# Expert stage of a two-block model: tokens picked in plain f32, first item fixed to the first expert, sum kept by rows

## The diff under test

The tokens are kept once, in f32, and gathered by plain f32 products; ScalarE takes the high part of the gathered tile and VectorE subtracts for the low one. The router too is multiplied in plain f32. The first item is always expert 0, so its loads and its pick don't wait for the plan. The residual is turned into rows before the loop; the second gate, spread over all partitions as a row, is multiplied into the weighed rows; the result rows are scattered as rows and added there. The final norm runs along rows. `EARLY` is 2 units split ahead of an item, in the place of five (`AHEAD`).

```diff
+        EARLY = 2
+        LONG += [1024] * EARLY
+        TOK = G[:, 0:2048].rearrange("p (a n) -> p a n", a=2)
+        XT = C[:, :, :].rearrange("p (a x) t -> p a (x t)", a=2)
...
@@ sync: loads
-            sp.wait_ge(plan_ready, 1)
             units = expert(0)
             for n in range(RAW):
                 load(MOE + n, units[n])
+            sp.wait_ge(plan_ready, 1)
...
@@ tensor
-            def gather(tok):
+            def gather():
                 for k in range(KT):
                     for a in range(2):
-                        last = mm(GP[:, k, :], tok[:, a, k * 128:(k + 1) * 128], sel[:, a, :], start=a == 0, stop=a == 1,
-                                  skip_group_check=True)
+                        last = f32(GP[:, k, :], TOK[:, a, k * 128:(k + 1) * 128], sel[:, a, :].bitcast(F32), a == 0, a == 1)
                 last.then_inc(pe_to_act, 1)
-            def scatter(r):
-                for d in range(4):
-                    for y in (Yhi, Ylo):
-                        at = (4 * r + d) * 128
-                        last = mm(ACC[:, 4 + d, :], y[:, at:at + 128], selT[:, :], start=y is Yhi, stop=y is Ylo,
-                                  skip_group_check=True)
+            def scatter(a):
+                for y in (Yhi, Ylo):
+                    for c in range(2):
+                        last = mm(ACC4[:, 2 + c, :], selT[:, a * 128:(a + 1) * 128], y[:, c * 512:(c + 1) * 512],
+                                  start=y is Yhi, stop=y is Ylo, skip_group_check=True)
                 last.then_inc(pe_to_dve, 1)
...
             def item(i):
-                pe.wait_ge(act_to_pe, heard.next("act_to_pe"))
...
                         if g == NG - 1:
-                            pe.wait_ge(act_to_pe, heard.next("act_to_pe"))
-                            gather(TOKlo)
+                            pe.wait_ge(dve_to_pe, heard.next("dve_to_pe"))
                         pe.wait_ge(dve_to_pe, heard.next("dve_to_pe"))
...
             for k in range(KT):
-                pe.wait_ge(dve_to_pe, heard.next("dve_to_pe"))
-                for i, h in enumerate((Hhi, Hlo)):
-                    last = f32(W[0:NE, 3, 0:T], rt[:, k, :], h[:, k, :].bitcast(F32), k == 0 and i == 0, k == KT - 1 and i == 1)
+                pe.wait_ge(act_to_pe, heard.next("act_to_pe"))
+                last = f32(W[0:NE, 3, 0:T], rt[:, k, :], TT[:, k, :], k == 0, k == KT - 1)
...
+            for c in range(2):
+                last = f32(W[:, 1 + c, :], ones[:, :], diagonal[:, 4 * c:4 * c + 4, :].rearrange("p k n -> p (k n)"))
+            last.then_inc(gate_spread, 1)
...
@@ scalar
-                upto(FFU + 2)
-                act.wait_ge(pe_to_act, heard.next("pe_to_act"))
-                A_(Hlo[:, :, 0:128], GP, ACT.Copy).then_inc(act_to_pe, 1)
-                upto(FFU + AHEAD)
+                upto(FFU + EARLY)
...
@@ vector
+            def low_rows():
+                dve.wait_ge(act_to_dve, heard.next("act_to_dve"))
+                V.tensor_tensor(Hlo[:, :, 0:128], GP, Hhi[:, :, 0:128].bitcast(F32), ALU.subtract).then_inc(dve_to_pe, 1)
...
             def weigh_rows():
-                link(V.tensor_scalar(Y, YP, now[:, 4:5], None, ALU.mult))
+                link(V.scalar_tensor_tensor(Y, YP, now[:, 4:5], gate_row, ALU.mult, ALU.mult))
...
-            def add_tiles(r):
+            def add_rows(a):
                 dve.wait_ge(pe_to_dve, heard.next("pe_to_dve"))
-                for d in range(4 * r, 4 * r + 4):
-                    ins = V.scalar_tensor_tensor(X[:, d, :], ACC[:, 4 + d % 4, :], MOD[:, 1, 40 + d, 0:1], X[:, d, :],
-                                                 ALU.mult, ALU.add)
-                return ins
+                return V.tensor_tensor(XT[:, a, :], XT[:, a, :], ACC4[:, 2:4, :].rearrange("p c n -> p (c n)"), ALU.add)
...
                 upto(FFU)
+                low_rows()
                 low(NG - 1)
-                upto(FFU + AHEAD)
+                upto(FFU + EARLY)
...
+            select(0)
+            tell("dve_to_pe")
...
+            link(V.memset(active[:, 0:1], 1.0))
...
@@ vector, after the loop
-            for d in range(KT):
-                dve.wait_ge(scattered, d // 4 + 1)
-                o = ACC[:, 4 + d, :] if d < 4 else W[:, (d - 4) // 2, d % 2 * T:d % 2 * T + T]
-                V.scalar_tensor_tensor(X[:, d, :], o, MOD[:, 1, 40 + d, 0:1], X[:, d, :], ALU.mult, ALU.add
-                                       ).then_inc(x_final, 1)
...
+            for c in range(2):
+                dve.wait_ge(scattered, c + 1)
+                for a in range(2):
+                    part = XT[:, a, c * 512:(c + 1) * 512]
+                    V.tensor_tensor(part, part, (ACC4[:, 2 + a, :], W[:, a, :])[c], ALU.add).then_inc(tokens_final, 1)
...
+            for a in range(2):
+                for c in range(2):
+                    cols2 = slice(c * 512, c * 512 + 512)
+                    V.scalar_tensor_tensor(OUT[:, a, cols2], XT[:, a, cols2], small[:, 10 + a:11 + a], gain_row[:, cols2],
+                                           ALU.mult, ALU.mult).then_inc(out_ready, 1)
```

More of the change, by code:

```diff
@@ L54 @@
 PER = {
-    ("pe", "items"): {"act_to_pe": 3, "dve_to_pe": 16},
-    ("act", "items"): {"pe_to_act": 9, "dve_to_act": 1},
-    ("dve", "items"): {"pe_to_dve": 2, "act_to_dve": 13, "dve_done": 3},
+    ("pe", "items"): {"act_to_pe": 1, "dve_to_pe": 17},
+    ("act", "items"): {"pe_to_act": 8, "dve_to_act": 1},
+    ("dve", "items"): {"pe_to_dve": 2, "act_to_dve": 14, "dve_done": 3},
 }
@@ L275, in program @@
                              "params_taken", "c_turned", "c_copied"))
-        rows_weighed, rows_high, rows_split, scattered, x_final, x_summed, x_scaled, out_turned, out_copied = (
-            sem(n) for n in ("rows_weighed", "rows_high", "rows_split", "scattered", "x_final", "x_summed", "x_scaled",
-                             "out_turned", "out_copied"))
+        rows_weighed, rows_high, rows_split, scattered, tokens_final, tokens_squared, mean_ready, root_ready, out_ready = (
+            sem(n) for n in ("rows_weighed", "rows_high", "rows_split", "scattered", "tokens_final", "tokens_squared",
+                             "mean_ready", "root_ready", "out_ready"))
+        gain_in, gate_diagonal, gate_spread, gate_kept, x_rows, x_kept = (
+            sem(n) for n in ("gain_in", "gate_diagonal", "gate_spread", "gate_kept", "x_rows", "x_kept"))
         dev_ready, conv_scaled, ret_scaled, tail_high, tail_split = (
@@ L443, in program @@
         YP = ACC[:, 0:4, :].rearrange("p k t -> p (k t)")
-        TOKhi, TOKlo = (g[:, :, :].rearrange("p (a x) t -> p a (x t)", a=2) for g in (Ghi, Glo))
+        TOK = G[:, 0:2048].rearrange("p (a n) -> p a n", a=2)
+        XT = C[:, :, :].rearrange("p (a x) t -> p a (x t)", a=2)
+        OUT = S[:, 0:2048].rearrange("p (a n) -> p a n", a=2)
+        gate_row, gain_row = S[:, 2048:3072], S[:, 3072:4096]
         GP = ACC[:, 4:8, :].rearrange("p k (x t) -> p (k x) t", x=2)
@@ L555, in _, with expert, planned @@
                     stream(inst + "out", [cols(A["w_out_2"][l], n * 128, 128) for n in range(KT)])
-            sp.wait_ge(plan_ready, 1)
-            def expert(q):
-                e = sp.value_load(plan[0:1, bass.ds(q + 16, 1)], min_val=0, max_val=NE - 1)
+            def expert(e):
                 return item_units(*(lay(A[k].rearrange("o e k n -> (o e) k n"), e)
                                     for k in ("moe_w_gate_2", "moe_w_up_2", "moe_w_down_2")))
+            def planned(q):
+                return sp.value_load(plan[0:1, bass.ds(q + 16, 1)], min_val=0, max_val=NE - 1)
             units = expert(0)
@@ L565, in _ @@
                 load(MOE + n, units[n])
+            sp.wait_ge(plan_ready, 1)
             n_items = sp.value_load(plan[0:1, 40:41], min_val=1, max_val=ITEMS)
             with sp.Fori(0, n_items) as i:
-                units = expert(i)
+                units = expert(planned(i))
                 for n in range(RAW, FFU):
                     load(MOE + n, units[n], i)
-                units = expert(i + 1)
+                units = expert(planned(i + 1))
                 for n in range(RAW):
                     load(MOE + FFU + n, units[n], i)
[L574 to L579, removed]
+            for a in range(2):
+                for c in range(2):
+                    sp.wait_ge(out_ready, 2 * a + c + 1)
+                    cols2 = slice(c * 512, c * 512 + 512)
+                    sp.dma_start(out[0, a * 128:(a + 1) * 128, cols2], OUT[:, a, cols2]).then_inc(stored, 16)
             sp.wait_ge(stored, 64)
@@ L621, in _ @@
                     pool.dma_start(S[:, 2816:5376], kept[l]).then_inc(kept_in, 16)
+            pool.wait_ge(weight_used, start["x1out"] + 1)
+            nc.gpsimd.tensor_tensor(diagonal[:, :, :], ident[:, :].unsqueeze(1).broadcast_to([128, KT, 128]),
+                                    MOD[:, 1, 40:48, 0:1].broadcast_to([128, KT, 128]), ALU.mult).then_inc(gate_diagonal, 1)
```

(133 more changed lines are left out.)

36 lines of the change are left out of this document (18 added, 18 removed).

## The program it belongs to

```python
def swiglu_2(h, w_gate, w_up, w_down):
    return (jax.nn.silu(h @ w_gate) * (h @ w_up)) @ w_down

def moe_swiglu(h, router, w_gate, w_up, w_down):
    bsz, n, d = h.shape
    t = h.reshape(-1, d)
    logits = (t @ router).astype(jnp.float32)
    top_val, top_idx = lax.top_k(logits, TOP_K)
    top_w = jax.nn.softmax(top_val, axis=-1)
    combine = jnp.sum(jax.nn.one_hot(top_idx, N_EXPERTS, dtype=jnp.float32) * top_w[..., None], axis=1).astype(h.dtype)
    out = jnp.zeros_like(t)
    for e in range(N_EXPERTS):
        out = out + combine[:, e:e + 1] * swiglu_2(t, w_gate[e], w_up[e], w_down[e])
    return out.reshape(bsz, n, d)
...
# d = 1024, hidden width 2816, f32; last layer of second_block
        x = x + g2 * channel_mixer(rmsnorm(x, norm2_g[layer]) * (1 + sc2) + sh2, layer, ...)
    return rmsnorm(x, final_g)
```

## Where the time went without the edit

| what | value |
|---|---|
| median of 3 executions (lowest to highest) | 3153.09 us (3149.59 to 3156.07) |
| the profiled execution: own time, span | 3147.45 us, 3145.6 us |
| TensorE busy | 3013.0 us (96%) |
| VectorE busy | 2230.4 us (71%) |
| ScalarE busy | 1765.3 us (56%) |
| loop of items in the profile | about 2324 to 3123 us, 8 items |
| granted TensorE clock 2300 to 2350 us, 2350 to 2400 us | 0.80, 1.00 |
| mean DMA rate 2500 to 2600 us | 347 GB/s, busy share 0.95 |

### One profiled run, no edit

How to read it: one execution, slowest core, us unless ns; L and a number is a source line. 1 busy time by engine, 2 the same in 40 slices (tenths; PEclk the granted TensorE clock), 3 DMA queues, 4 the chain that set the end, 5 groups by cost and what they waited for, 6 DMA issues and landing times.

```text
span 3145.6 us, 51259 instructions
## 1 busy us (share of the span) xinstructions
PE 3013.0 (96%) x18945; PEld 2644.4 (84%) x18945; DVE 2230.4 (71%) x3148; ACT 1765.3 (56%) x2450; POOL 36.9 (1%) x73
## 2 busy tenths in 40 slices
PE   8999999899989999989999999899989999999998
PEld 7988788799979987987979888787968888888887
DVE  6667664666776666666666675566568998889887
ACT  4446543444653446455444443455457787778886
POOL 2000000000000000000000000000000000000000
PEclk9999999999999999999999999999989999999999
DMA  8854555786438644634768565444459999999997
GB/s 245 271 177 134 160 162 185 222 274 183 150 111 274 185 127 143 169 100 135 217 219 254 175 202 153 127 115 127 121 203 327 382 342 344 333 346 374 338 347 276
DMA packets 662934, 686.63 MB, mean 218 GB/s; under 512 B 22670, under 2 KB 518001, under 8 KB 661440
## 3 DMA queue, kind: packets, MB, share of 16 engines
q1 hardware_dynamic: 658432, 665.06, 66.0%
q0 software_dynamic: 4144, 18.74, 1.7%
q10 hardware_dynamic: 144, 0.07, 0.0%
HBM read 680.10 MB, written 3.67 MB: 217 GB/s over the span
## 4 chain that ended last, share of the span: by engine, by line
PE 83%; DVE 9%; ACT 4%; issue 3%; DMA 1%; DVEq 1%; SPq 0%; ACTq 0%
PE W L636 30%; PE ACC L636 19%; PE W L719 15%; PE W L720 7%; PE W L629 5%; PE ACC L629 3%; DVE wlo L1690 2%; PE ACC L1058 1%; ACT whi L1261 1%; DVE TT L1716 1%; DVE R L1709 1%; DVE HB L1712 1%; DVE wlo L2126 1%; DVEq L1677 1%; PE W L1076 1%
## 5 line engine op out<-in xcount | busy, mean ns | idle before, releaser
L1690 DVE TENSOR_TENSOR wlo<-raw,whi 128x1024 fp32r<-128x1024 f32 (+3 forms) x684 | 768.5, 1143 | 420.4 <-ACT whi L1261 419.1
L719 PE MATMUL W<-HB,whi 128*128 128x512 f32 x2112 | 763.9, 404 | 25.5 <-DVE HB L1712 14.9
L1261 ACT ACTIVATE whi<-raw 128x1024 fp32r<-128x1024 f32 (+3 forms) x684 | 658.0, 984 | 64.5 <-DMA raw<-in_ffn_w_in 36.2
L2126 DVE TENSOR_TENSOR wlo<-raw,whi 128x1024 fp32r<-128x1024 f32 x528 | 616.1, 1219 | 70.5 <-ACT whi L1564 63.4
L1564 ACT ACTIVATE whi<-raw 128x1024 fp32r<-128x1024 f32 x528 | 547.1, 1060 | 93.8 <-PE W L636 34.2
L720 PE MATMUL W<-HB,wlo 128*128 128x256 f32 x2112 | 596.5, 282 | 0.0
L636 PE MATMUL W<-HB,whi 128*128 128x256 f32 x2640 | 495.3, 290 | 22.4 <-DVE HB L1712 16.4
L719 PEld LDWEIGHTS W<-HB,whi 128*128 128x128 f32 x2112 | 400.5, 190 | 134.7 <-issue 21.0
L636 PE MATMUL W<-whi,HB 128*128 128x512 f32 (+1 forms) x1664 | 479.9, 373 | 2.7 <-DVE wlo L2126 1.5
L636 PEld LDWEIGHTS W<-HB,whi 128*128 128x128 f32 x2640 | 418.8, 195 | 33.4 <-issue 20.7
L720 PEld LDWEIGHTS W<-HB,wlo 128*128 128x128 f32 x2112 | 403.5, 191 | 0.0
(11 more groups left out here) (418 smaller groups left out, 3967.2 us busy)
## 6 DMA issues: line engine op xcount, KB each, us to landing
raw<-in_moe_w_gate SPq DMA_DIRECT2D x183, 512.0 KB, 5.6
raw<-in_moe_w_up SPq DMA_DIRECT2D x180, 512.0 KB, 5.6
raw<-in_ffn_w_in SPq DMA_DIRECT2D x176, 512.0 KB, 4.0
raw<-in_moe_w_down SPq DMA_DIRECT2D x176, 512.0 KB, 5.6
raw<-in_w_in SPq DMA_DIRECT2D x105, 512.0 KB, 4.1
raw<-in_ffn_w_out SPq DMA_DIRECT2D x88, 512.0 KB, 3.6
scratch<-in_w_mod SPq DMA_DIRECT2D x54, 512.0 KB, 7.0
raw<-in_mix_w_in SPq DMA_DIRECT2D x48, 512.0 KB, 3.8
```

The costliest lines, as they stand in the source:

```text
L719: mm(o, wh[:, w], HB[:, k, :], start=k == 0, stop=False, skip_group_check=True)
L1261: A_(whi[:, g % SPLIT, 0:LONG[g]], raw[:, g % RAW, 0:LONG[g]], ACT.Copy).then_inc(weight_high, 1)
L1690: V.tensor_tensor(wlo[:, g % RAW, 0:LONG[g]], raw[:, g % RAW, 0:LONG[g]], whi[:, g % SPLIT, 0:LONG[g]].bitcast(F32), ALU.subtract).then_in ...
L2126: V.tensor_tensor(wlo[:, g % RAW, :], raw[:, g % RAW, :], whi[:, g % SPLIT, :].bitcast(F32), ALU.subtract).then_inc(weight_split, 1)
```

## Expected

The prediction took the loop to be bound by TensorE at 99.4 us an item, VectorE following closely. From 3153 us it subtracted 8 (start) and 9 (end) and added 5 (loop): 3141 us, range 3126 to 3156.

## On the chip

The kernel now needs 0.98% less time.

The median fell from 3154.58 us to 3121.96 us (3119.73 to 3124.60), ratio 0.9902, interval 0.989 to 0.9914. The profiled execution took 3124.6 us with a span of 3122.8 us, 22.8 us under the span before.

The account below looks back on a forecast made before the run.

Parts of the forecast that it names:

- the shorter router, the early pick and the single gather: Routing before the loop: fewer router products, a pick not waiting for the plan, one gather for two; 8 us gained.
- some 4.2 were forecast: Before the loop: the router's products halve from sixteen to eight, from 8.74 us to about 4.5.
- some 5 were forecast: Before the loop: the first pick no longer waits for the plan, some 5 us of small VectorE steps.
- the gather at about 7 us: Before the loop: one plain gather costs as much as both did together, about 7 us at the low clock.
- The gate's spread over the partitions: Before the loop: spreading the gate takes back 1 to 2 us of the gain.
- the single gather in the loop: Inside an item: two gathers of 1.74 us become one of about 3.6 us, so nothing is won.
- the norm along rows and for fewer splits ahead of the exit: At the end: adds, row squares and four scalings replace the longer chain, fewer splits precede the exit; 9 us gained.
- the term of 5 us that the prediction added for the loop: In the eight items: two units split ahead, not five; TensorE waits 0.5 to 1 us more each, about 5 us.
- the 12 us forecast: Whole kernel: 8 us gained before the loop and 9 at the end, 5 lost in it; 3153 to 3141 us.
- The strongest way to a slower kernel: In the items: unhidden weight loads and lost lead cost 3 us each, 24 in all, about 3160 us; slower: chance 0.15.

Follow-up runs that it names:

- a second one: The changed kernel as it is, measured again beside the kernel before on one chip: 3126.27 us against 3152.99, ratio 0.9915 (0.9901 to 0.993).

## Afterwards

### Why the prediction was right in its direction and wrong in its size

**The main cause.** The kernel became faster because the two serial stretches around the loop became shorter: 13.4 us ahead of it (40.8 to 27.5 us from the last projection to the first item, rounded) and 10.1 us behind it (23.1 to 13.0). The items themselves gave 2.0 us of 798, about half of it at the start of the first one, where TensorE was granted 0.91 over the first 19.6 us after the change and 0.87 over the first 20.6 before. That is 25.5 us; the medians differed by 32.6 us in the first comparison and by 26.7 us in a second one.

**Right: the start, with its size too small.** The prediction gave 8 us for the shorter router, the early pick and the single gather. The router's products went from 8.74 to 3.63 us, 5.1 where some 4.2 were forecast. From the counts to the clearing products in front of the gather the chain went from 8.0 to 2.3 us, 5.6 where some 5 were forecast; with the pick of the first item put back behind the plan alone, the stretch took 33.7 us, 6.2 more. With pick and loads of the first item both put back, 6.9 of the 13.4 us stayed, which leaves them to the shorter router, the norm and the gather. The two gathers with their copies were 9.3 us from the first product to the first item's, and became 8.4. That is TensorE's clock and not the single gather: with the pick put back behind the plan, the single gather ran at a granted clock of 0.60 and the same steps took 9.4 us. The prediction put the gather at about 7 us; it took 4.91, at 0.73. In the whole stretch the granted clock was 0.94 after the change and 0.77 before. The windows of before and after (bounds, length, busy us of each engine, clock, DMA):

```profile
2284.00:2324.30 40.30, 25.95 (x128) 18.70 (x128) 19.71 (x66) 15.93 (x23) 0.00 (x0) 0.77 0.26 91
```

```profile
2286.20:2313.60 27.40, 19.76 (x116) 15.30 (x115) 16.82 (x61) 15.43 (x23) 0.00 (x0) 0.94 0.08 22
```

TensorE was busy 64% of the stretch before and 72% after. The clock has two levels, 1.2 and 2.4 GHz; before, the gathers ran wholly at the lower (0.50 from 2314 to 2324 us), after a stretch with TensorE busy for 5.5 of 13 us. The Trainium skill, "TensorE: Matmul & The Clock Gate", section "What's actually happening", says that the lower level is the default and that activity releases it; the trace agrees, with 0.50 behind the long wait for the plan. Another 1.9 us, not forecast, came between the last projection and the first product of the router: the norm's sum no longer waited 1.2 us for the last square, no low part (0.5 us) is taken ahead of the router, and the sum took 0.2 us less. The gate's spread over the partitions, forecast at 1 to 2 us, was nearly free: from the router's end to the counts 5.2 us against 4.9. A microsecond was left behind: 1.1 us pass between the subtraction's end and the first product of the loop (2312.55 to 2313.65), where the kernel before had 0.13. In the changed code TensorE reads the number of items only behind its wait for the subtraction, and before it did so ahead of the wait for the last copy; that this is the reason is argued from the code and was not tried.

**Right: the gather in plain f32 costs what two gathers did.** The prediction gave the single gather in the loop 3.6 us, as much as two gathers from high and low parts. It took 3.57 us against twice 1.74. The Trainium skill, "FP8 and Floating Point Precision", section "TensorE Precision Notes", counts four passes for true FP32. The trace shows two records a product and 112 ns a record (3.57 us over 32), so 223 ns a product; four passes of 128 columns at 2.4 GHz would be 213 ns by that page, an estimate, and the trace agrees within 5%.

**Right: the end, in part by the clock.** The prediction gave 9 us for the norm along rows and for fewer splits ahead of the exit; 10.1 were measured. 3.2 us are the pause between the last product and the last weighing: with five units split early in the changed kernel 2.5 us of it came back, and the remaining 0.7 fits the copy of the second gather, which wasn't tried alone. 1.1 us, not forecast, is the scatter behind this pause, 3.75 us at a granted clock of 0.50 before and 2.63 at 0.77 after. It is not the wider products: with five units the changed scatter took 3.79 us at 0.50. The other 5.7 us come from the norm along rows in place of the sum over partitions, eight scalings and sixteen turns; no run undid this part alone.

**Wrong: the loop.** The step that failed is the term of 5 us that the prediction added for the loop: with two units split ahead in place of five, TensorE would wait 0.5 to 1 us more an item. Measured against the kernel before, the loop lost nothing and gained 2.0 us. The lead itself has the price that was named: with five units split early again, an item took 98.80 us in place of 99.34, and the items 5.3 us less, 1.6 of them at the start of the first one. But the prediction set this against a loop that it took to be free of such waits, and it was not. TensorE waited for a split about once an item before (8 times, 1.5 us in total) as after (7 times, 1.4 us), and with five units in the changed kernel not at all. The kernel before needed 99.39 us an item in spite of its five units, since, by its chain of waits, ScalarE's copy of the second gather held up the rounding of the next units and VectorE stood idle for 2.77 us just ahead of the item's start. Taking the second gather away gave back about what the shorter lead took. Whether the smaller edits inside an item (two adds for eight, wider scatters) share in this wasn't tried alone.

**Where the rest of the gap lies.** Of the 13.5 us between the 12 us forecast and the 25.5 us of the stretches, 7.0 belong to the loop (the 5 us that weren't lost and the 2.0 gained), 5.4 to the start and 1.1 to the end. The first comparison exceeds the stretches by another 7 us, the second by 1.2: the unchanged part ahead of all this ended between 2282.7 and 2289.7 us from trace to trace. The strongest way to a slower kernel, 3 us an item from weight loads of the plain gather and from the lost lead, didn't come about: the gather took 3.57 us and the item 99.34.

**A cause that fell.** Weight transfers were not it, though the trace invited it: ScalarE waited 27.9 us for them in the loop before and not at all after. With the early loads alone put into the kernel before, those waits fell to 0.7 us and the time didn't move (ratio 0.9997, interval 0.998 to 1.0013). With the loads put back behind the plan in the changed kernel, the items took 796.1 us as in the change.

### What to carry to other kernels

Look for what a repeated loop already loses at its boundary before you charge it with a loss: run it once with the lead that you mean to take away, and once with the wait taken out. A serial stretch outside a loop of 800 us is short, but every microsecond of its chain counts in full, and here the products behind a shorter pause also ran at a higher clock. When a run of products becomes shorter, look at the granted clock before you credit the edit: here one and the same scatter took 2.63 us behind a short pause and 3.79 us behind a longer one. A wait that disappears from the trace is no gain until the engine behind it moves too.

### What the runs showed of the hardware that was not expected

The mean granted clock of one execution of the same kernel ranged from 0.975 to 0.983, and the time with it, from 3161.63 to 3145.07 us. Some of it shows at the pauses: the same sixteen records of a norm's sum took 3.73 us in one trace and 5.42 us in another (the one near 2014 us, before the change and in the changed kernel with the first pick put back behind the plan). A plain f32 product with 128 columns took about as long as two products of the one-pass format (223 ns against twice 109, from 1.74 us over 16), so keeping values in two parts for a gather saves nothing on TensorE.
